# Two attentions by pairs of heads, exponent products over 128 rows, and gates that load later, in a kernel of two transformer blocks

**Profile.** How to read it: one execution, slowest core, us unless ns; L and a number is a source line. 1 busy time by engine, 2 the same in 40 slices (tenths; PEclk the granted TensorE clock), 3 DMA queues, 4 the chain that set the end, 5 groups by cost and what they waited for, 6 DMA issues and landing times. The chain is left out here.

```text
span 5797.6 us, 67909 instructions
## 1 busy us (share of the span) xinstructions
PE 4646.1 (80%) x26256; PEld 3543.6 (61%) x26256; DVE 2750.9 (47%) x4731; ACT 1596.9 (28%) x2988; POOL 792.4 (14%) x1020
## 2 busy tenths in 40 slices
PE   6699996998697899999759657725997877379994
PEld 1588884665474678888647557722776446256663
DVE  1355555775562166777531177746662222222222
ACT  1222222444212134444221143314332221111110
POOL 0000000111000130000010043314000100223231
PEclk8699997998897999999969878857998888589997
DMA  6222221221652000000422200010004124368986
GB/s 209 51 83 89 84 88 69 79 73 36 180 169 87 30 30 6 8 7 8 131 99 87 93 15 30 4 55 13 6 8 143 41 74 141 138 260 344 358 341 237
DMA packets 372984, 580.30 MB, mean 100 GB/s; under 512 B 101285, under 2 KB 264357, under 8 KB 346933
## 3 DMA queue, kind: packets, MB, share of 16 engines
q1 hardware_dynamic: 310392, 459.99, 23.3%
q0 software_dynamic: 55360, 115.92, 5.8%
q10 hardware_dynamic: 6912, 0.05, 0.1%
HBM read 580.28 MB, written 129.74 MB: 122 GB/s over the span
## 5 line engine op out<-in xcount | busy, mean ns | idle before, releaser
L1502 PE MATMUL mp_acc<-h0T,mp_w 128*128 128x512 f32 (+1 forms) x3456 | 663.9, 355 | 12.8 <-DVE mp_w L1558 12.8
L1502 PEld LDWEIGHTS mp_acc<-h0T,mp_w 128*128 128x128 f32 x3456 | 573.0, 190 | 103.7 <-DVE mp_w L1558 13.2
L1010 PE MATMUL a_at_O<-a_at_pT,a_v 128*64 128x128 f32 x2560 | 307.3, 275 | 0.0
L1010 PEld LDWEIGHTS a_at_O<-a_at_pT,a_v 128*64 128x64 f32 x2560 | 276.7, 137 | 21.6 <-issue 21.6
L320 PE MATMUL n_pt<-constants,n_xn 128*128 128x128 f32 x368 | 89.5, 427 | 189.6 <-DVE n_xn L307 189.6
L536 PE MATMUL m_out_acc<-m_out_w,m_out_a 128*128 128x512 f32 x864 | 202.9, 394 | 16.8 <-DVE m_out_a L598 16.8
L2345 PE MATMUL hg_O<-hg_v,hg_M 128*128 128x128 f32 x1024 | 153.4, 313 | 74.8 <-DVE hg_M L2285 74.8
L1043 DVE TENSOR_REDUCE a_at_mx<-a_at_S 128x1 f32<-128x1280 f32 x128 | 190.9, 1492 | 31.4 <-PE a_at_S L991 31.4
L2834 DVE SCALAR_TENSOR_TENSOR moe_sg<-moe_th,moe_gu 128x256 f32<-128x256 f32 x48 | 20.2, 421 | 389.6 <-ACT moe_th L2800 389.6
L1064 ACT COPY a_at_pT<-a_at_S 128x512 f32<-128x512 f32 (+1 forms) x256 | 110.0, 482 | 334.4 <-PE a_at_S L998 334.4
L1565 DVE SCALAR_TENSOR_TENSOR mp_ca<-mp_u,m_cw,mp_ca 128x1284 f32<-128x1284 f32 x128 | 199.2, 1556 | 4.6
(11 more groups left out here) (544 smaller groups left out, 9639.6 us busy)
## 6 DMA issues: line engine op xcount, KB each, us to landing
mw_gate<-in_moe_w_gate_dram SPq DMA_DIRECT2D x32, 2048.0 KB, 14.9
mw_up<-in_moe_w_up_dram SPq DMA_DIRECT2D x32, 2048.0 KB, 19.9
mw_down<-in_moe_w_down_dram SPq DMA_DIRECT2D x32, 2048.0 KB, 12.4
mod_w<-in_mod_w_dram SPq DMA_DIRECT2D x12, 2048.0 KB, 8.0
mp_w<-in_m_in_w_dram SPq DMA_DIRECT2D x48, 512.0 KB, 4.0
scratch_cv<-mp_cv POOLq DMA_DIRECT2D x32, 640.0 KB, 3.2
scratch_sz<-mp_zo POOLq DMA_DIRECT2D x16, 640.0 KB, 3.7
ms_cx<-scratch_cv SPq DMA_DIRECT2D x8, 1280.0 KB, 7.2
```

Source lines behind the costliest of these rows:

```text
L1010: mm = pe.matmul(O[0:m, i % 2, w * P:w * P + P], vf(k), pT[:, i % 2, k], start=(k == 0), stop=(k == kt - 1))
L1502: mm = pe.matmul(pp[:, i % BANKS, 0:b - a], w[:, c % 2, k], h[:, k, a:b], start=(t == 0 and k == 0), stop=(t == 2 and k == KD - 1))
```

**Timings so far.**

| stretch | what runs | length | TensorE | VectorE | ScalarE | clock |
|---|---|---|---|---|---|---|
| 977 to 1370 | Mamba scan (steps run from 977.8 to 1435, 80 in all) | 393 | 387.67 | 291.61 | 189.56 | 0.94 |
| 1432 to 1680 | Mamba output projection, most of it | 248 | 170.62 | 134.28 | 54.94 | 0.86 |
| 2187 to 2797 | first attention, 128 steps | 610 | 607.78 | 444.78 | 276.69 | 0.99 |
| 4056 to 4351 | second attention, 64 steps | 295 | 292.67 | 195.76 | 112.13 | 1.00 |
| whole | | 5797.6 | 4646.1 | 2750.9 | 1596.9 | 0.886 |

**Reference program.**

```python
# 1. Mamba mixer (first block): 8 groups of 4 heads, chunks of 128 tokens, both directions
    seg = la_cum[:, :, :, None] - la_cum[:, :, None, :]
    decay = jnp.exp(jnp.where(causal, seg, -jnp.inf))
    cb = jnp.einsum('bclgn,bcsgn->bclsg', cc, bc)
    w = cb[..., None] * decay * dtc[:, :, None]
    y_diag = jnp.einsum('bclsgr,bcsgrp->bclgrp', w, xc)
    y_off = jnp.einsum('bclgn,bcgrpn,bclgr->bclgrp', cc, prev, jnp.exp(la_cum))
...
    return rmsnorm(y * jax.nn.silu(z), norm_w) @ out_w      # then gated by a row of the modulation

# 2. Attention of the first block: 16 query heads of 64, 4 key heads, 1024 queries, 1280 keys
    s = jnp.einsum('bqgrd,bkgd->bgrqk', q, k).astype(F32) * (A_HEADDIM ** -0.5)
    p = jax.nn.softmax(s, axis=-1).astype(v.dtype)
    o = jnp.einsum('bgrqk,bkgd->bqgrd', p, v)
...
    o_lat = (ol * jax.nn.silu(gl)) @ out_w

# 3. Attention of the second block (mixer): 8 heads, keys of 96, values of 64, 1024 queries, 1024 keys,
#    the same softmax; its output, beside that of a recurrence, goes through w_out
```

**Patch.** Mamba scan: the operands R, V and `both` of the exponents get 128 rows in place of 18; the rows beyond 18 hold zeros in R and `both`. Mamba output projection: the gate rows have a semaphore of their own, load after all weights, and only the first output row tile waits for them; the weight ring has 3 places in place of 2, the ring of activation parts 4 in place of 5. Attentions of both blocks: two neighbouring heads write to output rows 0 to 63 and 64 to 127, their products alternate, and half of a pair's products follow each step; the probabilities aren't divided, the sums' reciprocals are stored at the end (the scratch tensors `a_inv` and `m_inv`), and `out_project_t` multiplies its input by them. The attention across the memory keeps `attend`.

```diff
-    RA, RB = 3, 5
+    RA, RB, RW = 3, 4, 3
...
-        wb = f.sb("w", [P, 2, 2, HALF])
+        wb = f.sb("w", [P, RW, 2, HALF])
...
                 def load_w(p):
                     k, ns = 2 * (p // 2), slice(p % 2 * HALF, (p % 2 + 1) * HALF)
-                    if p >= 2:
-                        sp.wait_ge(w_split, p - 1)
-                    sp.dma_start(wb[:, p % 2], w[k * P:(k + 2) * P, ns].rearrange("(k p) n -> p k n", p=P)).then_inc(w_in[p % 2], 16)
+                    if p >= RW:
+                        sp.wait_ge(w_split, p - RW + 1)
+                    sp.dma_start(wb[:, p % RW], w[k * P:(k + 2) * P, ns].rearrange("(k p) n -> p k n", p=P)).then_inc(w_in[p % RW], 16)
 
                 with nc.allow_non_contiguous_dma(reason="vectors by channel"):
                     sp.dma_start(nw[:, :], col_view(A["m_norm_w"][0], kt)).then_inc(c_in, 16)
@@ -494,13 +494,14 @@
                 load_q(0)
                 load_w(0)
                 load_w(1)
+                load_w(2)
                 load_q(1)
-                for i, g in enumerate(gates):
-                    sp.dma_start(gb[:, i], row_bcast(g)).then_inc(c_in, 16)
-                for p in range(2, 4 * G):
+                for p in range(3, 4 * G):
                     load_w(p)
                     if p in (5, 9):
                         load_q((p + 3) // 4)
+                for i, g in enumerate(gates):
+                    sp.dma_start(gb[:, i], row_bcast(g)).then_inc(gates_in, 16)
...
                 def first_w(p):
-                    act.wait_ge(w_in[p % 2], 16 * (p // 2 + 1))
-                    first, _, whole, k = piece(p)
+                    act.wait_ge(w_in[p % RW], 16 * (p // RW + 1))
+                    first, second, whole, k = piece(p)
...
+                    if j == 0:
+                        v.wait_ge(gates_in, 16 * len(gates))
...
-                act.wait_ge(c_in, 16 * (3 + len(gates)))
+                act.wait_ge(c_in, 48)
...
+def attend_pairs(nc, name, C, heads, nq, nkeys, scale, sums):
...
+    units = [(h, q) for h in range(0, len(heads), 2) for q in range(nq)]
+    steps = [(h + e, q) for h, q in units for e in range(2)]
...
+        pT = f.sb("pT", [P, 4, kt, P])
...
+                def scores(i):
+                    h, q = steps[i]
+                    if i >= 2:
+                        pe.wait_ge(ev_a, i - 1)
+                        pe.wait_ge(ev_v, i - 1)
+                    for b, (a, z) in enumerate(banks):
+                        for c, (qT, kT) in enumerate(heads[h][0]):
+                            mm = pe.matmul(S[i % 2][:, b, 0:z - a], qT[:, q * P:(q + 1) * P], kT[:, a:z], start=(c == 0), stop=(c == len(heads[h][0]) - 1))
+                    mm.then_inc(s_done, 1)
+
+                def turn(i):
+                    pe.wait_ge(e_done, i + 1)
+                    for g, (a, z) in enumerate(groups):
+                        for k in range(a, z):
+                            mm = pe.transpose(S[i % 2][:, g, (k - a) * P:(k - a + 1) * P], pr[:, i % 2, k * P:(k + 1) * P], C["ident"])
+                    mm.then_inc(turned, 1)
+
+                def values(j, part):
+                    h, q = units[j]
+                    if part == 0:
+                        pe.wait_ge(ev_a, 2 * j + 2)
+                        pe.wait_ge(ev_v, 2 * j + 2)
+                        if j >= 2:
+                            pe.wait_ge(o_out, j - 1)
+                    for k in (range(0, cut), range(cut, kt))[part]:
+                        for e in range(2):
+                            mm = pe.matmul(O[e * m:(e + 1) * m, j % 2, 0:P], heads[h + e][1](k), pT[:, (2 * j + e) % 4, k], start=(k == 0), stop=(k == kt - 1))
+                    if part == 1:
+                        mm.then_inc(o_done, 1)
+
+                for i in range(n + 3):
+                    if i < n:
+                        scores(i)
+                    if 1 <= i <= n:
+                        turn(i - 1)
+                    if i >= 3:
+                        values((i - 3) // 2, (i - 3) % 2)
+                pe.wait_ge(rc_done, 1)
+                pe.wait_ge(o_out, len(units))
+                pe.transpose(O[0:n, 0, 0:P], rc[:, :], C["ident"]).then_inc(r_mm, 1)
+
+            @block.vector
...
+                def out(j):
+                    h, q = units[j]
+                    v.wait_ge(o_done, j + 1)
+                    if h >= 4:
+                        v.wait_ge(stored[h // 2 % 2], 16 * (h // 4))
+                    v.tensor_copy(o[:, h // 2 % 2, q * P:(q + 1) * P], O[:, j % 2, 0:P]).then_inc(o_out, 1)
+
+                for i in range(n + 4):
+                    if i < n:
+                        v.wait_ge(s_done, i + 1)
+                        v.tensor_reduce(mx[:, i:i + 1], S[i % 2][:, :, :].rearrange("p b n -> p (b n)")[:, 0:nkeys], AX.X, ALU.max).then_inc(mx_done, 1)
+                        v.wait_ge(mx_done, i + 1)
+                        v.tensor_scalar(nm[:, i:i + 1], mx[:, i:i + 1], -scale, None, ALU.mult).then_inc(nm_done, 1)
+                    if 1 <= i <= n:
+                        evict(i - 1)
+                    if i >= 5 and i % 2:
+                        out((i - 5) // 2)
+                v.wait_ge(e_done, n)
+                v.reciprocal(rc[:, :], sm[:, :]).then_inc(rc_done, 1)
+                v.wait_ge(r_mm, 1)
+                v.tensor_copy(rT[:, :], O[0:n, 0, 0:P]).then_inc(r_out, 1)
+
...
+                for i in range(n + 1):
+                    if i >= 1:
+                        evict(i - 1)
+                    if i < n:
+                        h, q = steps[i]
+                        act.wait_ge(nm_done, i + 1)
+                        if i >= 2:
+                            act.wait_ge(turned, i - 1)
+                        act.activation(pr[:, i % 2], S[i % 2][:, :, :].rearrange("p b n -> p (b n)")[:, 0:nkeys], ACT.Exp, bias=nm[:, i:i + 1], scale=scale, accum_out=sm[:, h * nq + q:h * nq + q + 1]).then_inc(e_done, 1)
+
+            @block.gpsimd
+            def _(g):
+                for x in range(len(heads) // 2):
+                    g.wait_ge(o_out, nq * (x + 1))
+                    g.dma_start(heads[2 * x][2], o[:, x % 2]).then_inc(stored[x % 2], 16)
+                g.wait_ge(r_out, 1)
+                g.dma_start(sums, rT[:, :]).then_inc(r_stored, 16)
+                for b in range(2):
+                    g.wait_ge(stored[b], 16 * len(range(b, len(heads) // 2, 2)))
+                g.wait_ge(r_stored, 16)
...
+        nk = sums.shape[0] // 2 if sums is not None else 0
+        inv = f.sb("inv", [P, 2, nk, P]) if sums is not None else None
+        inv_in, scaled = f.sem2("inv_in"), f.sem("scaled")
...
+                    if sums is not None:
+                        if i >= 2:
+                            sp.wait_ge(scaled, i - 1)
+                        for e in range(2):
+                            sp.dma_start(inv[e * 64:(e + 1) * 64, i % 2], sums[:, i * P:(i + 1) * P].rearrange("(k e a) t -> e a k t", e=2, a=1)[e].to_broadcast([64, nk, P])).then_inc(inv_in[i % 2], 16)
...
+                def divide(i):
+                    v.wait_ge(a_in[i % 2], 16 * (i // 2 + 1))
+                    v.wait_ge(inv_in[i % 2], 32 * (i // 2 + 1))
+                    v.tensor_tensor(a[:, i % 2, 0:nk], a[:, i % 2, 0:nk], inv[:, i % 2], ALU.mult).then_inc(scaled, 1)
+                    v.wait_ge(scaled, i + 1)
+
                 def prepare(i):
+                    if sums is not None:
+                        divide(i)
...
                       lambda c, j, g: qT[:, 4 * c:4 * c + 4, j * P:(j + 1) * P], rope=(0, 2, table), copies=1)
         heads = [([(qT[:, h], kT[:, h // 4, s]) for s in range(2)],
-                  [((lambda g: lambda k: vv[:, k, g * 64:(g + 1) * 64])(h // 4), 64)],
-                  [S["aoT"][h * 64:(h + 1) * 64, :]]) for h in range(16)]
-        attend(nc, "a_at", C, heads, LT, T, 64 ** -0.5)
-    out_project_t(nc, "a_out", C, S["aoT"], A["a_out_w"][0], LT, S["h1"][CTX:T, :], S["h2"], gate=S["mod"][0, 1, 2 * D:3 * D], silu_rows=S["ag"])
+                  (lambda g: lambda k: vv[:, k, g * 64:(g + 1) * 64])(h // 4),
+                  S["aoT"][h // 2 * P:(h // 2 + 1) * P, :]) for h in range(16)]
+        attend_pairs(nc, "a_at", C, heads, LT, T, 64 ** -0.5, S["a_inv"].rearrange("h (q t) -> (h q) t", t=P))
...
-    KR = 18
...
-        R, V = f.sb("R", [KR, SLOTS, 2, HALF], F32R), f.sb("V", [KR, 2, 2, T], F32R)
+        R, V = f.sb("R", [P, SLOTS, 2, HALF], F32R), f.sb("V", [P, 2, 2, T], F32R)
         M = f.sb("M", [P, 2, HALF], F32R)
-        ident, both = f.sb("ident", [P, P], F32R), f.sb("both", [KR, P], F32R)
+        ident, both = f.sb("ident", [P, P], F32R), f.sb("both", [P, P], F32R)
         sk = f.sb("sk", [P, HALF + 3 * P])
...
-                        v.tensor_copy(R[:, s, d], sk[0:KR, 0:HALF])
+                        v.tensor_copy(R[:, s, d], sk[:, 0:HALF])
...
-                v.tensor_copy(both[:, :], sk[0:KR, HALF + 2 * P:HALF + 3 * P])
```

(84 more changed lines are left out.)

**Outcome.** Faster: a run takes 4.1% less time than it did.

The changed kernel takes 5575.81 us (median of four runs, 5569.53 to 5589.51) against 5809.31 us (median of four, 5798.9 to 5853.0): 0.9592 of the time before, 95% interval 0.9552 to 0.9631. The profiled execution took 5571.79 us, its span is 5570.0 us, 227.6 us less than before.

What follows compares the result with a forecast made beforehand. TensorE was taken to bound both attentions and the scan; savings of 119 + 36 + 62 + 10 - 8 = 219 us off 5797.6 gave 5579, set at 5588 us because the runs' median lies above the profiled run; range 5535 to 5660.

Steps and rivals of the forecast that it cites:

- the sum of 5579: Whole kernel: savings of 119 + 36 + 62 + 10 - 8 = 219 us off 5797.6 us.
- The attention's term: Both attentions: paired products cut TensorE's step, then the maximum-copy-scores loop binds at 3.84 and 4.12 us; saves 119 and 36 us.
- The scan's term: Mamba scan: equal heights remove late weight loads at five or six height changes a step; 62 us taken as saved.
- The forecast's price of the changes: Mamba scan: five or six height changes a step at 0.18 us each, about 1 us a step.
- the step from 80 us down to 62: Mamba scan: 80 us over 80 steps cut to 62, as VectorE limits tile-turning steps at about 5.6 us.
- The cost of the reciprocals: Attention output projections: reciprocals' load and product ahead of each first tile, about 4 us each, 8 in all; elsewhere hidden under TensorE.
- The Mamba output projection: ScalarE, no longer released by the gates, starts some 8 us earlier; deeper ring may add a little: 10 us saved.
- The way in which the kernel could have become slower: Denser TensorE work lowers both attentions' clock to about 0.75, scan's gaps stay, added stages bring 5880 us; slower: chance 0.02.

**Why the prediction was right in sum and wrong in two of its terms.**

The forecast was 5588 us, within 5535 to 5660; the kernel takes 5575.81. The profiled execution was to become 219 us shorter, and it became 227.6 us shorter. That the sum is so near is in part luck: two terms missed and stand against each other. The scan brought 43 us more than forecast, and the reciprocals cost 28 us more. The 9 us between the sum of 5579 and the forecast of 5588 were not worked out; the median of the changed kernel lies 5.8 us above the span of its profile.

**Main cause.** The attentions (149.3 us) and the Mamba scan (105.0 us) bring more than the whole gain. In the attentions TensorE set the step. With the products of two heads alternating between output rows 0 to 63 and 64 to 127, a step's twenty instructions take 1.31 us in place of 2.40, and in the first attention the step falls from 4.79 to 3.87 us. With the same paired layout but all of one head's products after the other's, the twenty instructions take 2.40 us again and the first attention 612.5 us in place of 499.3. The Trainium skill, TensorEngine Tiling (Array Packing), section Key Properties, says that different tiles can execute loads of weights and matmuls in parallel; the traces agree, with 1.31 against 2.40 us. In the scan the exponents' operands no longer alternate between 18 and 128 rows, and six products take 1.57 us in place of 2.37; with 18 rows put back alone the scan takes 471 us in place of 347.

**The attention's term was right for the right reason.** It was argued from the scan, whose products alternate between two halves of 64 output rows at about 55 ns an instruction, and from the loop of maximum, copy and scores, which would bind at 3.84 us in place of TensorE's 3.6. Measured are 3.87 us, 117.4 us saved against 119 forecast: the scores start 0.15 us after the copy, where 0.06 had been taken. In the second attention it was 4.12 us forecast, 4.17 measured (4000.17 to 4004.34), 31.9 us against 36.

**What the prediction left unsaid: in the first attention neither part works alone.** Without the division but with the halves apart it takes 612.5 us, TensorE binding at 4.79 us a step; with the halves alternating but the division kept 608.6 us, because exponential, division, transposes and copies form a loop of 4.71 us. Before it took 617.2 us, with both changes 499.3. Two limits lay within 0.1 us of each other, and each hid the gain of removing the other. The second attention has 1024 keys in place of 1280 and score products that take 1.96 us in place of 1.39: there the division fits into the time of the scores, and the pairs alone bring it to 270.4 us, against 269.4 with both.

**The scan's term was too small: 62 us forecast, 105.0 measured.** The mechanism was right: where an operand of 18 rows and one of 128 follow each other, the next weights load late. Before, the load of the mask's weights started 0.43 us after the product ahead of it; with 128 rows in all it starts together with it. With 18 rows put back alone the six products take 2.37 us in place of 1.57 and the scan 471 us in place of 347; with 18 rows but two changes of height a step in place of six they take 1.69 us and the scan 391. The Trainium skill, TensorEngine Tiling (Array Packing), section Key Properties, states that changing the tiling mode, not just the tile, drains TensorE. The traces agree that switching has a price, 0.17 us for each of the four changes taken away ((2.37 - 1.69) / 4); that the 18 rows ran in another mode is not visible in a trace.

The forecast's price of the changes, about 1 us a step, was near: the six products give back 0.80 us, and the change into the first of them another 0.28 in most steps (from the start of the four state products ahead of it 0.78 us in place of 1.06). What missed was the step from 80 us down to 62, and the clock. VectorE was taken to bind at about 5.6 us in the steps that also turn tiles, and so to eat part of the gain. It does bind in the changed scan, in the median step without a pause, but lower: at 5.31 us in the 35 steps that turn tiles (5.91 before) and at 3.98 in the 44 others (5.31 before), from one of its products for the weights to the next. And the granted clock wasn't in the sum at all: 0.94 before, 0.89 with 18 rows put back, 1.00 in four kernels with 128 rows. Of its two levels, 1.2 and 2.4 GHz, a share of 0.94 means 12% of the time at the lower one: by an estimate from these rows half of 0.12 x 451, 27 us of work lost.

**The cost of the reciprocals was too low: 8 us forecast for both projections, 36.2 measured.** The step that failed reads: their load and product ahead of the first tile cost about 4 us, elsewhere the product hides under TensorE. In the first attention's projection the loss was 32.2 us; with the reciprocals neither loaded nor multiplied there the stretch is back at 135.4 us, exactly as before. The load takes 13.5 us in the median from issue to landing and holds up not one tile but two, by 9.8 and 11.7 us; the second tile's load is issued behind all of the weights, 28.3 us after the first tile's, and VectorE can use it 17.7 us later. In the six other tiles the product comes before the gate's product, for which TensorE was already waiting 0.99 us; it now waits 2.25, and these waits make 7.6 us; in two of the tiles the granted clock was 0.77 in place of 1.00, the last 3.1 us. A profile that names a wait at that spot (25.5 us ahead of the gate's transposes) had said that nothing more could hide there. The second attention's projection has no gate and takes half the rows; it lost 4.0 us, as forecast.

**The Mamba output projection** gave 14.4 us, 10 forecast: with the gate rows loaded after the weights ScalarE starts 6.8 us earlier (8 forecast); the rest comes later in the phase. The weight ring is also one place deeper, and no run separates the two.

**The way in which the kernel could have become slower** (denser work lowers TensorE's granted clock) did not come: both attentions keep a granted clock of 0.99 to 1.00, and the scan's rose from 0.94 to 1.00.

**What to carry to other kernels.**

Before costing the removal of work, write down every loop that runs within a few per cent of the step: in the first attention two changes that bring 5 and 9 us alone bring 118 together. Look for weight loads that idle 0.24 us "for nothing" ahead of each large product: operands of another height next to each other may be the reason, and grouping by height gives more than half of it back without padding (60 of 104 us in this scan). The note alone proves nothing: the second attention's score products show the same 0.24 us and the same 0.43 us from one to the next though all their operands have 128 rows. Those operands are plain float32, where the first attention's and the scan's exponent operands are fp32r; no run tested whether that is the reason. Work that is moved out of a loop must land where no engine is already being waited for. Small repeated rows can come late even when they are issued ahead of the weights, as the first tile's were here (9.8 us more); no run tried another place for them.

**What the runs showed of the hardware that was not expected.**

- The granted clock fell in a stretch in which TensorE was shown busy nearly throughout (465.79 of 471 us, clock 0.89), while it stayed at 1.00 in one with more idle time (330.52 of 347). With the 18-row products grouped by height it was 0.97 (369.32 busy of 391). The busy share of these three stretches, counted from modelled ends, does not put their clocks in order.
- With 18 rows and the products in their first order the clock differed between two kernels whose scans are the same (0.94 in one, 0.89 in the other), and the scan by 20 us with it; the four with 128 rows agreed to 1 us.
- Two loads of reciprocals, each 64-fold copies of short rows, 256 KB, take 13.5 us in the median to land in the first attention's projection; the attention's output, 512 KB in one load beside them, takes 5.7 us. The gate's and the residual's loads of 512 KB, 5.7 and 4.2 us before, take 11.9 and 12.8 beside the reciprocals, and 5.7 and 4.3 again with the reciprocals left out: without the small loads the large ones are fast again. Why the small ones are slow themselves was not tested.
